# Which attention branches carry the later adaLN chunks

### What does this kernel compute?

```python
for l in range(DEPTH):                       # DEPTH = 2
    mod = (cond @ w_ada[l] + b_ada[l])[:, None, :]        # 1024 -> 6 * 1024
    sh_m, sc_m, g_m, sh_f, sc_f, g_f = jnp.split(mod, 6, axis=-1)
    h = rms_norm(x, norm_mix_g[l]) * (1.0 + sc_m) + sh_m
    x = x + g_m * token_mixers(h, ...)                    # four branches, each gated
    h = rms_norm(x, norm_ffn_g[l]) * (1.0 + sc_f) + sh_f
    x = x + g_f * moe_ffn(h, ...)
```

### What was edited?

In layer 0, A, C and D take 16 chunks each, one in every step from 2 to 17, and B none. In layer 1, A and C take 11 (steps 2 to 12), D takes 10 (steps 2 to 11). The list of pieces, which sets the order of loads and of GpSimd's work, follows from the same function.

```diff
 def ada_during(l, b, i0, i1):
     rest = [(l, n) for n in range(ADA_FIRST, ADA_CHUNKS)] + [(l + 1, n) for n in range(ADA_FIRST) if l + 1 < DEPTH]
-    each = len(rest) // 4
-    steps = [2 + m * 15 // each for m in range(each)]
-    return [a for i, a in zip(steps, rest[b * each:(b + 1) * each]) if i0 <= i < i1]
+    turns = [(w, 2 + m) for m in range(16) for w in (A, C, D)]
+    mine = sorted(turns[:len(rest)])
+    return [a for (w, i), a in zip(mine, rest) if w == b and i0 <= i < i1]
```

### What does the profiler show before the change?

How to read it: one execution, slowest core, us unless ns; L and a number is a source line. 1 busy time by engine, 2 the same in 40 slices (tenths; PEclk the granted TensorE clock), 3 DMA queues, 4 the chain that set the end, 5 groups by cost and what they waited for, 6 DMA issues and landing times.

```text
span 1906.8 us, 23730 instructions
## 1 busy us (share of the span) xinstructions
PE 1636.0 (86%) x8880; PEld 1368.7 (72%) x8880; DVE 1133.2 (59%) x1867; ACT 728.8 (38%) x995; POOL 790.0 (41%) x291
## 2 busy tenths in 40 slices
PE   5899987799999967999559998789989997889992
PEld 5787765677777757888448877566877776778881
DVE  5326468656666575777451444766565567567773
ACT  1333243334332332667233324443333224256660
POOL 2335343344655424344334434315536353335442
PEclk9999998899999988999769998989989999889996
DMA  8245352246543108899442323223323221789994
GB/s 277 67 133 177 115 164 90 79 140 194 171 147 122 67 23 316 295 383 382 152 153 89 110 80 100 67 69 108 113 89 111 89 69 43 251 286 382 383 352 156
DMA packets 248930, 314.31 MB, mean 165 GB/s; under 512 B 8161, under 2 KB 196193, under 8 KB 248801
## 3 DMA queue, kind: packets, MB, share of 16 engines
q1 hardware_dynamic: 231568, 255.38, 40.9%
q10 hardware_dynamic: 12080, 38.34, 5.2%
q0 software_dynamic: 5152, 18.88, 2.8%
HBM read 268.53 MB, written 44.04 MB: 164 GB/s over the span
## 4 chain that ended last, share of the span: by engine, by line
PE 52%; DVE 25%; DMA 6%; POOL 5%; issue 4%; ACT 4%; SPq 3%; ACTq 0%; DVEq 0%; POOLq 0%
PE pj L427 13%; PE pj L428 12%; PE pj L429 12%; PE ov L581 4%; PE sc L565 4%; DVE hT_lo L1598 3%; SPq L1912 2%; ACT hT_hi L867 2%; POOL w_lo L1762 2%; DVE ada_part L1231 2%; DMA raw<-in_w_in 2%; PE tr L573 2%; PE pj L555 2%; POOL merged L1790 2%; DVE aux L1414 1%
## 5 line engine op out<-in xcount | busy, mean ns | idle before, releaser
L427 PE MATMUL pj<-w_hi,hT_hi 128*128 128x256 f32 (+3 forms) x1744 | 621.6, 356 | 40.5 <-DVE hT_lo L1640 18.1
L1762 POOL TENSOR_TENSOR w_lo<-raw,w_hi 128x2048 fp32r<-128x2048 f32 (+2 forms) x85 | 392.4, 4617 | 557.4 <-ACT w_hi L867 557.3
L428 PE MATMUL pj<-w_lo,hT_hi 128*128 128x256 f32 (+3 forms) x1744 | 599.4, 344 | 0.0
L429 PE MATMUL pj<-w_hi,hT_lo 128*128 128x256 f32 (+3 forms) x1744 | 599.2, 344 | 0.0
L427 PEld LDWEIGHTS pj<-w_hi,hT_hi 128*128 128x128 f32 x1744 | 340.3, 195 | 99.0 <-issue 30.3
L429 PEld LDWEIGHTS pj<-w_hi,hT_lo 128*128 128x128 f32 x1744 | 338.7, 194 | 37.5
L428 PEld LDWEIGHTS pj<-w_lo,hT_hi 128*128 128x128 f32 x1744 | 339.7, 195 | 32.2 <-issue 0.5
L867 ACT ACTIVATE w_hi<-raw 128x2048 fp32r<-128x2048 f32 (+2 forms) x94 | 178.3, 1896 | 224.1 <-PE pj L429 162.4
L1756 POOL TENSOR_TENSOR raw<-raw,cond 128x1024 f32<-128x1024 f32 x80 | 152.3, 1909 | 161.1 <-DMA raw<-in_w_ada 161.1
L1231 DVE TENSOR_REDUCE ada_part<-raw 128x128 f32<-128x1024 f32 x80 | 157.8, 1973 | 1.5 <-POOL raw L1756 1.4
L581 PE MATMUL ov<-val,probT 128*128 128x64 f32 x640 | 102.4, 295 | 39.8 <-DVE probT L1426 32.2
(11 more groups left out here) (298 smaller groups left out, 2609.9 us busy)
## 6 DMA issues: line engine op xcount, KB each, us to landing
raw<-in_w_in SPq DMA_DIRECT2D x48, 1024.0 KB, 6.2
raw<-in_w_ada SPq DMA_DIRECT2D x80, 512.0 KB, 4.0
y_rows<-val ACTq DMA_DIRECT2D x34, 512.0 KB, 6.7
x_rows<-mask SPq DMA_DIRECT2D x23, 512.0 KB, 8.0
gate<-in_e_up SPq DMA_DIRECT2D x11, 1024.0 KB, 13.9
gate<-in_e_gate SPq DMA_DIRECT2D x11, 1024.0 KB, 13.0
merged<-in_e_down SPq DMA_DIRECT2D x11, 1024.0 KB, 11.2
merged<-in_e_up SPq DMA_DIRECT2D x10, 1024.0 KB, 12.6
```

The costliest lines, as they stand in the source:

```text
L427: nc.tensor.matmul(dst, sta[0], mov[0], start=first, stop=False)
L428: nc.tensor.matmul(dst, sta[0], mov[1], start=False, stop=False)
L429: return nc.tensor.matmul(dst, sta[1], mov[0], start=False, stop=final)
L1762: nc.gpsimd.tensor_tensor(wlo(p), raws(p), whi(p).bitcast(F32), ALU.subtract).then_inc(*ev("w_low_by_pool", p))
```

### How long did it take before?

| what | value |
|---|---|
| median of 3 runs | 1909.23 us (1902.54 to 1910.55) |
| profiled execution, span | 1906.8 us |
| TensorE (PE) busy | 1636.0 us, 86% |
| VectorE (DVE) busy | 1133.2 us, 59% |
| ScalarE (ACT) busy | 728.8 us, 38% |
| GpSimd (POOL) busy | 790.0 us, 41% |
| busy PE, DVE, 180 to 200 us (layer 0, A) | 18.44 of 20, 12.47 of 20 |
| busy PE, DVE, 280 to 300 us (layer 0, B) | 15.15 of 20, 17.05 of 20 |
| busy PE, DVE, 460 to 480 us (layer 0, C) | 19.02 of 20, 16.09 of 20 |
| B, from the scores of step 1 to the turn of the outputs, layer 0 | 250.84 to 364.30: 113.5 us |
| the same in layer 1 | 1171.58 to 1280.72: 109.1 us |

### Did it help?

The edit cost 2.4% of the run time.

The changed kernel takes 1953.43 us (median of 4 runs, 1948.11 to 1959.42) against 1906.06 us before: a ratio of 1.0245, 95% interval 1.022 to 1.0271. It is slower by 47 us. (1909.23 us, from which the prediction starts, is the median of the first three of four runs of the kernel before.) The profiled execution has a span of 1957.6 us against 1906.8 us.

What follows compares the result with a forecast made beforehand. TensorE's pace was taken to bound the first, third and fourth attention branches, and a VectorE, ScalarE and TensorE chain stick-breaking. The terms summed as 1909 - 26 + 56 = 1939 us; predicted 1938 us, range 1908 to 1962.

Steps and rivals of the forecast that it cites:

- What the stick-breaking branch (B) gives back: Stick-breaking loses twelve chunks in layer 0 and eight in layer 1: 17 and 9 us back, 26 in all.
- Two gate turns: In each of the six other attention branches, gate weights come about 3.4 us late twice: 41 us.
- The ring itself: Loop of chunk sum, gate load, rounding, low part and next weighing: about 21 us a group against TensorE's 17.7.
- The end of the layer-0 branches: Branch weights stand behind six chunks; ScalarE waits at step 13, delaying two exponentials: about 5 us in three branches, 15.
- The strongest way to the other side: Gate weights only about 1 us late a turn, no end wait, stick-breaking gives 30 us: 1891 us; chance of faster 0.14.

### Why was the prediction right on the direction and short on the size?

The main cause of the measured +47 us: the next gate and branch weights were queued behind four or six chunks of the adaLN weights, each of which waits for a buffer that VectorE frees by summing an earlier chunk. Issued behind the second of these chunks, and nothing else changed, the kernel took 1909.3 us in place of 1953.4, so 44 us hang on that order. Within it lies a second effect, the clock: at these waits TensorE fell to 1.2 GHz in each of the six branches that had taken the chunks (A, C and D, in two layers), though not at every wait. The same 8880 matmuls were busy for 1657.9 us in place of 1636.0, and for 1637.2 us with the weights issued early.

- What the stick-breaking branch (B) gives back, forecast as 17 us in layer 0 and 9 in layer 1, 26 in all: near. It gave 29.7 us (17.0 in layer 0, 12.7 in layer 1).
- Two gate turns, each about 3.4 us late, in those six branches, 41 us. The ring itself, from one gate piece's low part (the part of the weights that GpSimd makes) to the next, came out as forecast: 21.6 to 23.2 us in the six branches from the low part for step 8 to that for step 12, where I had said about 21. Up to the scores of step 15 the six branches lost 47.2 us. That this is near 41 is partly luck, since two misses cancel. The first turn, steps 8 to 11, cost the six branches 33.6 us together and not half of 41: TensorE waited there 0.6 to 2.5 us for the low part, as forecast, but then, in four of them, also 1.8 us for VectorE, which stood 3.0 to 4.5 us until GpSimd had weighed the next chunk, and it went on at the lower clock. In the first branch the gate product at the second turn took some 5 us, twelve matmuls 0.42 us apart, where one at full clock takes 2.8. Neither the wait on VectorE nor the clock was in the sum. The second turn cost 11.6 us, 10.9 of it in A and C of layer 0. In the other four branches steps 8 to 11 had themselves come to take 23.1 to 25.7 us, longer than the ring, and TensorE waited at most 0.2 us for the second low part.
- The end of the layer-0 branches, forecast as 5 us in each of three, 15 in all: this is the term that was mis-sized most. The end is the part behind the scores of step 15, and it measured 34.4 us. ScalarE's wait for the late branch weights was there, and carried 20.4 us: the ends fell from 65.0 to 44.6 us with these weights issued early, and to 44.4 us with ScalarE's rounding moved behind the exponentials. The other 14.0 us I had not in the sum at all. The sums of steps 16 and 17 stand where TensorE has no gate product left to work on; each puts 1.8 us on the chain, and the value product behind the last of them took 1.82 us, where it took 1.12 with these sums away. With these six chunks taken out of those steps the ends fell by 14.7 us, to 29.4.
- The total: 1938 us forecast, 1953.4 measured, inside the range of 1908 to 1962. With the measured terms the sum is 47.2 + 34.4 - 1.7 (the ends in layer 1, a little shorter) - 29.7 = 50.2 us between the two profiled executions, against a forecast of 30.
- The strongest way to the other side, that VectorE and the queue have slack enough to keep the weights on time: it did not come about. Even with the weights issued early the changed distribution did not beat the kernel before (1909.3 against 1906.7 us). The three branches in layer 0 still cost 30.9 us more: 11.8 for the chunk loads themselves (cut to an eighth, they gave that back), and most of the remaining 19.1 for the last two sums (14.7, by the run without them).

What stays open: some 5 us in branch C of layer 0, where VectorE also has the statistics of branch D to make; it was not tried alone. The effect of the clock was read from the traces, not isolated by a run; so was the wait on VectorE at the gate turns.

### What carries over to other kernels?

Work that looks like idle filler may carry a place in a queue with it. Before moving it, write down for each load that stands behind it which buffer it waits for, and go round the loop once: load, round, low part, filler, sum, next load. If that is longer than the compute between two uses, each added item costs its whole distance, here one step. The order of issue is then the cheaper thing to change, but it is a trade as well: here it was worth 44 us to one distribution and cost the other 11. Filler is dear at the tail of a stage, where the matmuls that hid it have ended. And a term that comes out near in sum is worth a look turn by turn: here the first turn cost more than forecast and the second, in four branches of six, hardly anything.

### What did the runs show of the hardware?

- TensorE's granted clock fell to half at some waits. In the end of the first branch it waited 7.8 us for the exponentials, and in the four-microsecond windows from 224 to 240 us the granted clock was 0.50 throughout, with short waits still coming in between; it was 1.00 again in the window from 244 us. The last value product took 1.82 us there and 1.12 us where the sums had been taken away.
- A 512 KB chunk took 8.00 us to land in the first branch of layer 0, with a 1 MB piece and two 512 KB stores issued just before it on the same queue, and 4.25 us in layer 1, with the 1 MB piece and no stores.
- What a chunk costs in stick-breaking isn't in proportion: twelve cost 17.0 us in layer 0 (116.8 against 99.8), six in every second step 14.5 us (114.6 against 100.1). With the weights issued early in both, the twelve cost 19.8 us (119.9 against 100.1). Why the six cost so much was not looked for.
